# Moving small work between engines around the key-value stage of a two-layer trunk

**Trace summary.** How to read it: one execution, slowest core, us unless ns; L and a number is a source line. 1 busy time by engine, 2 the same in 40 slices (tenths; PEclk the granted TensorE clock), 3 DMA queues, 4 the chain that set the end, 5 groups by cost and what they waited for, 6 DMA issues and landing times.

```text
span 1557.1 us, 21392 instructions
## 1 busy us (share of the span) xinstructions
PE 1517.1 (97%) x7953; PEld 1282.5 (82%) x7953; DVE 1244.2 (80%) x1133; ACT 1029.1 (66%) x972; POOL 28.1 (2%) x40
## 2 busy tenths in 40 slices
PE   7999999998999999999999999999999999999997
PEld 7889999988988788888888888888888888888876
DVE  6874444478785888888898898898898898889886
ACT  5744434465574677777777777777787787777774
POOL 1000000010000000000000000000000000000000
PEclk9999999998899999999999999999999999999999
DMA  9559855537311799999999999999999999999970
GB/s 301 210 131 219 297 179 184 188 121 260 117 55 64 245 354 380 348 352 379 347 348 380 354 352 373 358 347 370 366 343 365 367 352 350 374 348 350 379 280 28
DMA packets 209373, 448.21 MB, mean 288 GB/s; under 512 B 9307, under 2 KB 53691, under 8 KB 209324
## 3 DMA queue, kind: packets, MB, share of 16 engines
q1 hardware_dynamic: 204780, 431.41, 77.8%
q0 software_dynamic: 4112, 15.34, 4.3%
q10 hardware_dynamic: 432, 0.79, 0.2%
HBM read 442.26 MB, written 5.24 MB: 287 GB/s over the span
## 4 chain that ended last, share of the span: by engine, by line
PE 86%; DVE 6%; DMA 4%; ACT 3%; issue 1%; SPq 1%; DVEq 0%; ACTq 0%
PE ps L1621 23%; PE ps L1623 23%; PE ps L1622 23%; PE ps L1650 3%; PE ps L1652 3%; PE ps L1651 3%; DMA raw<-in_ffn_w_gu_dram 3%; DVE wlo L999 2%; PE ps L2125 2%; ACT whi L602 1%; DMA raw<-in_rg_w_in_dram 1%; PE ps L2011 1%; PE ps L1639 1%; PE ps L1998 1%; PE ps L2099 0%
## 5 line engine op out<-in xcount | busy, mean ns | idle before, releaser
L999 DVE TENSOR_TENSOR wlo<-raw,whi 128x2048 fp32r<-128x2048 f32 x408 | 929.6, 2282 | 234.3 <-ACT whi L602 232.2
L602 ACT ACTIVATE whi<-raw 128x2048 fp32r<-128x2048 f32 x408 | 778.2, 1909 | 353.4 <-PE ps L1623 253.8
L1621 PE MATMUL ps<-whi,xeh 128*128 128x512 f32 x896 | 359.5, 401 | 0.0
L1623 PE MATMUL ps<-whi,xel 128*128 128x512 f32 x896 | 354.6, 396 | 0.0
L1622 PE MATMUL ps<-wlo,xeh 128*128 128x512 f32 x896 | 354.3, 395 | 0.0
L1623 PEld LDWEIGHTS ps<-whi,xel 128*128 128x128 f32 x896 | 168.8, 188 | 40.5
L1622 PEld LDWEIGHTS ps<-wlo,xeh 128*128 128x128 f32 x896 | 168.9, 188 | 37.8
L1621 PEld LDWEIGHTS ps<-whi,xeh 128*128 128x128 f32 x896 | 168.8, 188 | 37.5
L1650 PE MATMUL ps<-xTh,whi 128*128 128x256 f32 x624 | 178.3, 286 | 2.9 <-DVE xTl L1058 1.5
L1621 PE MATMUL ps<-whi,hth 128*128 128x512 f32 x448 | 178.7, 399 | 0.0
L1623 PE MATMUL ps<-whi,htl 128*128 128x512 f32 x448 | 177.4, 396 | 0.0
(11 more groups left out here) (311 smaller groups left out, 1445.9 us busy)
## 6 DMA issues: line engine op xcount, KB each, us to landing
raw<-in_moe_w_gu_dram SPq DMA_DIRECT2D x224, 1024.0 KB, 5.2
raw<-in_moe_w_down_dram SPq DMA_DIRECT2D x112, 1024.0 KB, 5.2
raw<-in_ffn_w_gu_dram SPq DMA_DIRECT2D x24, 1024.0 KB, 5.8
raw<-in_ffn_w_down_dram SPq DMA_DIRECT2D x12, 1024.0 KB, 5.2
raw<-in_rg_w_in_dram SPq DMA_DIRECT2D x8, 1024.0 KB, 13.0
raw<-in_ple_w_gate_dram SPq DMA_DIRECT2D x8, 1024.0 KB, 5.0
raw<-in_rg_w_out_dram SPq DMA_DIRECT2D x4, 1024.0 KB, 12.8
raw<-in_nsa_w_q_dram SPq DMA_DIRECT2D x4, 1024.0 KB, 7.4
```

Of the source, the lines that this page charges most:

```text
L602: nc.scalar.activation(whi[:, n % SPL, 0:width], raw[:, n % RAW, 0:width], ACT.Copy)\
L999: v.tensor_tensor(wlo[:, n % SPL, 0:width], raw[:, n % RAW, 0:width], whi[:, n % SPL, 0:width].bitcast(F32), ALU.subtract).then_inc(lo_don ...
L1621: mm(to, sh, mh_, start=start, stop=False)
L1623: return mm(to, sl, mh_, start=False, stop=stop)
```

**Timings so far.**

- median of 3 runs: 1560.67 us (1558.63 to 1561.01)
- profiled execution: time, span: 1558.94 us, 1557.1 us
- busy TensorE, VectorE, ScalarE, GpSimd: 97%, 80%, 66%, 2%
- chain that ended last, by engine: TensorE 86%, VectorE 6%, DMA 4%, ScalarE 3%
- mean granted TensorE clock: 0.99

**Reference program.**

```python
def rmsnorm(x, g):
    y = x * lax.rsqrt(jnp.mean(x * x, axis=-1, keepdims=True) + EPS)
    return y * g

# layer 0
x = x + recurrent_block(rmsnorm(x, g_mix[0]), ...)
x = x + swiglu(rmsnorm(x, g_ffn[0]), ffn_w_gu[0], ffn_w_down[0])
x = x + sigmoid(rmsnorm(x, g_ple[0]) @ ple_w_gate[0]) * (p[0] @ ple_w_proj[0])
# shared keys and values: six projections, two of them compressed by a small MLP
kv = (rmsnorm(x, kv_norm) @ w_kv).reshape(B, S, 6, 2, 64)
k_cmp = gelu(blocks(k_ct) @ cmp_k_w1) @ cmp_k_w2     # the same for v_cmp
# layer 1
h = rmsnorm(x, g_mix[1])
proj = h @ w_q                                       # queries and gates
x = x + attention(...) @ w_o                         # compressed, selected and window branch, bias by distance
x = x + moe_ffn(rmsnorm(x, g_ffn[1]), ...)           # 8 experts, the best 2 of each token
x = x + sigmoid(rmsnorm(x, g_ple[1]) @ ple_w_gate[1]) * (p[1] @ ple_w_proj[1])
out = rmsnorm(x, g_final)
```

**Patch.** Four things are moved. The mixer norm's rows (four pieces of 128 x 512) are scaled by GpSimd, in two instructions each, in place of one instruction each on VectorE; the mixer's gains are loaded earlier for that. Four copies out of PSUM (one value row block, the transposed values, and the second halves of the two compressions' sums) go from VectorE to ScalarE, and VectorE adds the sums after it has split the transposed rows. The transposed probabilities of the first two heads go to PSUM banks 5 and 7 in place of 2 and 3, so the wait for the compressed logits moves from heads 0 and 1 to heads 2 and 3. The write of the bias table waits for the fifth block of the feed-forward. TensorE also reads the number of extra items ahead of the expert loop in place of behind it.

```diff
+        def prob_bank(n):
+            return (5, 7)[n] if n < 2 else 2 + n % 2
...
             pool.wait_ge(rev_done, 1)
+            pool.wait_ge(fh_done, 5)
             pool.dma_start(scratch, rev[:, 0:384].unsqueeze(1).broadcast_to([H, P, 384])).then_inc(rev_out, 16)
...
             load_gain(3)
+            load_gain(4)
             pool.wait_ge(x_upd, U_KV)
...
-            load_gain(4)
+            pool.wait_ge(gain_in[0], 32)
+            pool.wait_ge(xT_ps, 4 * N_KV + 4)
+            for t, h in quarters:
+                cs = slice(BANK * h, BANK * (h + 1))
+                nc.gpsimd.tensor_scalar(xn[:, t, cs], X[:, t, cs], rstd[:, t:t + 1], None, ALU.mult)\
+                    .then_inc(pool_scaled, 1)
+                pool.wait_ge(pool_scaled, 2 * t + h + 1)
+                nc.gpsimd.tensor_tensor(xn[:, t, cs], xn[:, t, cs], gain[:, 0, cs], ALU.mult).then_inc(xn_done, 1)
             load_gain(5)
...
+            def move_half(w):
+                act.wait_ge(pe_used, C_W1 + 2 * w + 2)
+                nc.scalar.activation(hidr[:, w, :], ps[32:32 + G * NC, w, 0:HID], ACT.Copy).then_inc(half_moved, 1)
...
+            nc.scalar.activation(vT[:, 1, :], ps[:, 7, 0:S], ACT.Copy).then_inc(kd_done, 1)
             hi_to(C_W1 + 3)
             hi_to(C_W1 + 4)
-            units(0)
+            move_half(0)
+            act.wait_ge(vn_ps, 1)
+            nc.scalar.activation(vn[:, :, :], ps[:, 3, :].rearrange("p (r n) -> p r n", r=2), ACT.Copy)\
+                .then_inc(vn_done, 1)
             for t, h in quarters:
                 xT_hi(N_MIX1, t, h)
+            units(0)
             hi_to(C_W1 + 6)
+            move_half(1)
             units(1)
...
                     lo_to(C_W1 + 2)
-                    for t in range(TB):
-                        rows_of(N_MIX1, t, xn_done)
-            dve.wait_ge(pe_used, C_KV + 3)
-            v.tensor_copy(vT[:, 1, :], ps[:, 7, 0:S]).then_inc(kd_done, 1)
             def add_parts(w):
-                dve.wait_ge(pe_used, C_W1 + 2 * w + 2)
-                link(v.tensor_copy(hidr[:, w, :], ps[32:32 + G * NC, w, 0:HID]))
+                dve.wait_ge(half_moved, w + 1)
                 v.tensor_tensor(hidr[:, w, :], ps[0:G * NC, w, 0:HID], hidr[:, w, :], ALU.add).then_inc(unit_sum, 1)
             lo_to(C_W1 + 4)
-            dve.wait_ge(vn_ps, 1)
-            v.tensor_copy(vn[:, :, :], ps[:, 3, :].rearrange("p (r n) -> p r n", r=2)).then_inc(vn_done, 1)
-            add_parts(0)
             for t, h in quarters:
                 xT_lo(N_MIX1, t, h)
+            add_parts(0)
+            lo_to(C_Q + 1)
             add_parts(1)
...
-                v.tensor_copy(PTs[:, n % 2, 0:wp], ps[:, 2 + n % 2, 0:wp]).then_inc(PTv_done, 1)
+                v.tensor_copy(PTs[:, n % 2, 0:wp], ps[:, prob_bank(n), 0:wp]).then_inc(PTv_done, 1)
...
-                if n < 2:
-                    pe.wait_ge(sc_done, n + 1)
+                if n in (2, 3):
+                    pe.wait_ge(sc_done, n - 1)
...
                 if n in (3, 7):
+                    wait_copied(pe, 1)
                     compressed_probs(n // 4)
...
             pe.wait_ge(tokid_done, 1)
+            pe.wait_ge(meta_done, 1)
+            over = nc.tensor.value_load(metai[0:1, 0:1], min_val=0, max_val=3)
...
                 item_body(i, True)
-            pe.wait_ge(meta_done, 1)
-            over = nc.tensor.value_load(metai[0:1, 0:1], min_val=0, max_val=3)
```

More of the change, by code:

```diff
@@ L306, in trunk @@
         unit_sum = sem("unit_sum")
+        half_moved = sem("half_moved")
+        pool_scaled = sem("pool_scaled")
         vn_ps = sem("vn_ps")
@@ L1997, in transposes @@
                         o = P * ((b + 1) * br + k)
-                        last = nc.tensor.transpose(ps[:, 2 + n % 2, o:o + P], Psb[:, n % 2, br, P * k:P * k + P], ident)
+                        last = nc.tensor.transpose(ps[:, prob_bank(n), o:o + P], Psb[:, n % 2, br, P * k:P * k + P], ident)
                 last.then_inc(PT_ps, 1)
```

**Effect.** The edit hardly moved the run time (-0.35%).

The changed kernel takes 1555.79 us (median of 8 executions, 1553.77 to 1557.85) against 1560.84 us of the kernel before beside it. The ratio is 0.9965, with a 95% interval of 0.9953 to 0.9977: about 5 us or 0.35% faster.

A forecast was written before the change was run, and what follows sets the result against it. TensorE was taken as the engine the others feed where the change acts, waiting mostly on VectorE. Gains of 4.8 + 1.3 + 1.3 + 1.4 + 0.7 = 9.5 us gave 1551.2 us, range 1546.5 to 1556.

The forecast's parts named there:

- four places: Key-value stage 4.8 + 1.3 us, attention 1.3 us, feed-forward 1.4 us and loop end 0.7 us, together 9.5 us.
- 4.8 of waits: Key-value stage: the value copy's 2.8 us wait goes, and some 1.4 of the gate weights' 3.4 us stay.
- 1.3 of clock: Key-value stage: product behind the gate-weight wait at half clock, up to 2.7 us lost; half counted as won, 1.3 us.
- whether GpSimd would be done in time: Key-value stage: GpSimd starts near 350 us, TensorE wants rows near 372; 2 us for each of eight instructions would do.
- Attention, 1.3 us gain forecast: Attention start: first transposes skip the logits wait, but VectorE makes both sets before copying probabilities: 1.3 of 2.6 us won.
- Feed-forward, 1.4 us forecast: Feed-forward: bias write moves to where the ring of seven chunks is full, so the late weight split's 1.4 us go.
- The ring: Feed-forward: seven chunks, full where the write moves; a load took 38.96 us beside it, just under the time they cover.
- Loop end, 0.7 us forecast: End of expert loop: the register load's 1.1 us go, perhaps 0.4 come back ahead of the loop.
- the range's upper end: Whole kernel: forecast 1551.2 us, range 1546.5 to 1556 us.
- The strongest way to slower: Write starves feed-forward for 39 us, GpSimd delays VectorE's splits: 13 us or more back, about 1564 us; chance slower 0.04.

**Why the prediction was partly right and partly wrong.**

The kernel became 5.05 us faster (1560.84 to 1555.79 us); 9.5 us were forecast, as a sum of gains at four places. The main cause of the gain is the key-value stage: with that part alone (the mixer's rows on GpSimd, four copies on ScalarE, VectorE's order changed) the kernel took 1557.27 us, 3.9 us less than the kernel before. VectorE has less to do there, TensorE waits less and spends less of the stage at its lower clock, and so it reaches the attention sooner. The rest comes from the bias table's later write. One of the four places came out with the wrong sign, and one brought nothing.

**Key-value stage, 6.1 us forecast (4.8 of waits and 1.3 of clock): the mechanism was right, the sizes were not.** From the last bias product to the first scores the stage takes 67.6 us on average where the part is in, and 72.5 where it isn't: 4.9 us less. The waits gave less than forecast. The wait for the value copy (2.8 us) went, and the gate product's fell from 3.4 to 2.2 us, where 1.4 were forecast. And a new wait of 1.4 us stands inside the first compression. The forecast checked only whether GpSimd would be done in time; it didn't charge what GpSimd does to VectorE meanwhile. While GpSimd scaled the rows, three of VectorE's small steps grew: the mask from 0.18 to 1.03 us, the block sums (the first compression's input) from 1.92 to 3.09, their low part from 1.16 to 1.41. That is 2.3 us more on VectorE just ahead of the weights that the first compression waits for. With the rows back on VectorE all three had their old durations, and this wait was gone. So waits fell by 2.6 us (2.8 + 3.4 to 2.2 + 1.4) in the profile of the kernel after, not by 4.8; in the four other kernels with the whole part they still come to 4.6 to 5.4 us.

The clock gave more than forecast. The six microseconds from 386 us went from a mean granted clock of 0.55 to 1.00, and from the gate product to the hidden units' transposes it took 10.4 us in place of 11.4. Over the whole stage the mean granted clock is 0.91 in the kernel before, 0.95 in the kernel after and 0.97 in the four others: as an estimate, 6.5 us of full clock lost in the kernel before (0.09 of 72.2 us) and 2 to 3.4 us with the part. That the clock gave the remainder is worked out from this; no run set it by itself. The runs don't part the rows from the copies either. With the rows back on VectorE and the copies left on ScalarE, the waits came to 4.3 us, hardly more than with both moved; the stage took 70.3 us at a mean clock of 0.91, and most of its time at the lower level was one stretch that had begun before the rows' turn.

**Attention, 1.3 us gain forecast: wrong, nothing won.** The step that failed was to take half of the 2.6 us wait for the logits as time to be won. The new banks alone made the kernel 2.1 us slower (1562.83 against 1560.72 us, ratio 1.0014, interval 1.0005 to 1.0023). VectorE makes both sets of logits ahead of the first copy and the first mask ahead of the second. The forecast named the logits, but it means that nothing is won, not half. The copy of the second head starts 7.6 us behind the first scores with the old banks and with the new, and TensorE waits 2.7 us for copies where it waited 2.6 for logits.

What was lost on top goes with the place of a stretch at the lower clock. In the profiles of all eight kernels the order holds: where the clock is full again 10.4 to 11.7 us behind the first scores (three kernels with the old banks), the way to the last scores takes 51.2 to 52.0 us; at 12.0 us (new banks, bias table written early) it takes 52.1, at 13.7 to 15.5 us (four with the new banks) 52.7 to 53.0. The early place seems to cost little, as VectorE sets the pace there: it was busy for 6.35 of the 6.80 us at the lower level in the kernel before, and for 4.74 of 6.80 with the banks alone. TensorE was busy equally long in both, 5.7 us. That the clock is the cause is argued from this order; no run set the clock by itself, and as its place differs among kernels with the same banks, part of it can be chance. With the old banks put back into the full change the time was 1554.95 us and the ratio level (0.9967 against 0.9965), so the loss is shown for the banks alone and not within the full change. Moving VectorE's copies ahead of the logits brought the compressed transposes 1.2 us forward and left the time at 1555.41 us, so the wait at that one place is not what sets the stage's length.

**Feed-forward, 1.4 us forecast: right.** With the table written early again, and all else as changed, the kernel took 1557.38 us, 1.6 us more, and the wait of 1.4 us was back. In all eight profiles the stage takes 207.2 or 207.3 us with the early write and 205.6 with the late one. The ring covers the same write in the middle of the feed-forward, as was forecast.

**Loop end, 0.7 us forecast (1.1 less 0.4): wrong, nothing.** The 1.1 us that TensorE stood for the register load did go, and its last scatter came 1.1 us earlier, counted from the last token product. But the next step is VectorE's, and that was not looked at. VectorE's instructions there, in the kernel after:

```profile
1515.53 2.28 DVE L1024 TENSOR_TENSOR wlo<-raw,whi 128x2048 fp32r<-128x2048 f32 x1
1517.73 1.40 DVE L1557 SCALAR_TENSOR_TENSOR X<-ps,combo,X 128x512 f32<-128x512 f32 x2
```

The update of the rows starts when the weight split ahead of it ends, 2.20 us behind the split's start, as it did in the kernel before (1518.14 and 1520.34 us). So from the last token product to the end of the embedding both kernels take 121.2 us. The wait had nothing behind it.

The sum that the runs show is -4.9 (key-value), -1.6 (feed-forward), +1.0 (attention) and +0.1 (loop): -5.4 us. The measured time lies 0.2 us inside the range's upper end of 1556 us. That is luck: the range left room for about half of the forecast gain, and no more came.

The strongest way to slower, a starved feed-forward and delayed splits at 1564 us, was half seen: the feed-forward did not starve, but GpSimd did delay VectorE, by 2.3 us; nothing like the 13 us came.

**What to carry to other kernels.**

A wait in the profile is worth at most what the next engine in the chain can take up: before counting it, look at what that engine does at that moment (here a weight split and a set of logits stood in the way, and 1.1 and 2.6 us were worth nothing). Work moved to GpSimd has to be charged twice, for its own time and for what it takes from VectorE's instructions on operands in SBUF beside it (here 2.3 us, for 2.65 us moved). And when a short stage holds a stretch of lower clock, look which engine sets the pace there: in these eight profiles the stage was shorter by about a microsecond where the stretch fell while VectorE was the limit. That is an order seen, not a cause shown.

**What the runs showed of the hardware.**

How far GpSimd and VectorE hold each other up depended here on the operands. GpSimd's scaling of 128 x 512 took 1.57 us beside VectorE's subtractions from PSUM, and those kept their pace (1.29 us for two). Beside weight splits, whose two inputs both lie in SBUF, it took 5.80 us, ending 1.35 us behind them, and the splits kept theirs (4.48 us for two). VectorE lost where it came second: 0.18 to 1.03 us for a mask of 30 columns, 1.92 to 3.09 us for two sums. The Trainium skill says on this, in the page "SBUF — State Buffer", section "Who interferes with whom": "A DVE instruction with two SBUF inputs contends with a GpSimd instruction that reads SBUF". The rows above agree for the splits and the sums, and the subtractions with one input in PSUM went free. The mask reads a single tensor, from SBUF, and was held up as well, so two inputs in SBUF were not the only case.

The spread between executions of one kernel goes mostly with the clock: of the eight of the kernel after, those with a mean granted clock of 0.993 had spans of 1551.9 and 1552.1 us, and that with 0.987 had 1556.0 us. A single profile therefore can't weigh a part that is worth 1 or 2 us; stages of several profiles can.
